# Splitting the first tile's V groups between tile 1's top-k and tile 2's recurrence, and keeping four groups of each later tile for the query

## The chip, the cores and the metric

One core of a Trainium2 chip runs the whole program. The metric is the device time of one execution in microseconds (us); lower is better. Everything is f32.

## What is computed

One step of a streaming encoder layer, for 64 sample tokens with a cache and for 16 meta tokens and 512 prompt tokens. A mixer (forgetting attention with 8 heads beside an HGRN2 recurrence with 4 heads) is followed by an output projection and a residual, and then by PEER, a retrieval of single-neuron experts, which is where this case plays:

```
q = (xb @ w_query).reshape(T, PEER_HEADS, 2, PEER_HALF)
s = jnp.einsum('thcd,hcnd->thcn', q, sub_keys)
...
top_s, top_j = lax.top_k(cand, PEER_TOPK)
eidx = jnp.take_along_axis(cidx, top_j, axis=-1)
gate = jax.nn.softmax(top_s.astype(jnp.float32), axis=-1).astype(xb.dtype)
act = jax.nn.gelu(jnp.einsum('thkd,td->thk', expert_u[eidx], xb), approximate=False)
return jnp.einsum('thk,thkd->td', gate * act, expert_v[eidx])
```

Each token takes 8 x 16 = 128 experts. For each, a row of 1024 numbers is fetched from `expert_u` and one from `expert_v`, by index, so the rows come by gathers. Over all tokens these are most of the bytes that the program reads.

## The kernel before, in words

**Tiles.** The tokens form five tiles: tile 0 holds the sample and meta tokens, tiles 1 to 4 hold 128 prompt tokens each. Per tile the engines go through the same stages: the mixer's eight attention heads (places `head0` to `head7`), the recurrence (`levels`, `masks`, `gram0` to `gram3`), the norm of its output and the transposes of that, the output projection with weights streamed through a small ring (`streamed`, PE L1230 into PB), x1 and its RMS norm (DVE L1556 to L1561, semaphore `h2_ready`), the transposes of the normalised rows (PE L1241), the query (its resident half PE L1251, its streamed half PE L1230 into PA), the query's transposes (L1263), the scores (L1272, semaphore `ps_done`) and the top-k on DVE (L1577 to L1634), whose last result for the gathers is the index tile (L1630).

**Expert rows.** The experts that tile t-1 has chosen are fetched and used while tile t goes through its stages. POOL issues the gathers: 128 rows by 1024 f32 each, 512 KB, one gather for each of a tile's 128 columns of U (L589) and of V (L595); tile 0 has 64 columns. DVE consumes a U gather with one dot (L1384). PE consumes four V gathers as a group (`weighted_quads`, L1041), with diagonals of the gates that ACT makes (`diagonals`, L817); the sums gather in the PSUM tile PD. After a tile's last V group ACT copies PD to SBUF (L914, semaphore `y_part_ready`), and SP stores the copy to `y_dram` (L548).

**The order of the work around the change.** Tables say at which place of a tile how many dots and groups stand: `DOT_PLACES` gives DVE's dots (8 at `start`, 8 in each head, and so on, 12 at `out`, 25 at `rows`), `LEFT_PLACES` the groups that were left of the tile before the last, `NEXT_PLACES` the groups of the last tile that run in the top-k (`top`). From these tables one list, `order`, is built, in which the groups of a place are spread evenly among its dots. POOL issues the gathers in this order, and each goes to the next of 17 slots of a ring in SBUF: gather n waits in `slot_free` until the consumer of gather n-17 has finished, whether that is a dot or a group. PE, DVE and ACT each run through their own program in order. A group waits for its four gathers and its diagonals, and everything behind it on PE waits with it.

In PE's program the call for the place `rows` stands between the streamed output projection and the wait for `h2_ready`; the call for `pq0` stands between the two halves of the query. Before the change no table gives these two places a group. On ACT, `diagonals(t, "rows")` stands before the evacuation of the transposed rows (L926), and the three evacuations L926, the two of the query (the second L932) and those of its transposes (the first L937) follow each other.

`FIRST_NEXT` says how many groups of tile 0 (16 in all) run in tile 1's top-k: 16 before.

Of the kernel before, what the change touches and what calls it, by code (L numbers as in the profile page):

```python
# [25 lines left out]
ACT = mybir.ActivationFunctionType  # L26
# [11 lines left out]
HEADS = 8  # L38
# [45 lines left out]
    ("out", 12), ("rows", 25)]  # L84
LEFT_PLACES = [("start", 1)] + [(f"head{h}", 1) for h in range(HEADS)] + [
    ("levels", 3), ("masks", 3), ("gram1", 2), ("gram2", 2)]
NEXT_PLACES = [("top", 13)]

FIRST_NEXT = 16

# [23 lines left out]
def build(nc, x_prompt, x_sample, cache_kt, cache_v, cache_logf, state_hgrn, meta_tokens, w_in,  # L114
# [4 lines left out]
    with ExitStack() as ctx:  # L119
# [168 lines left out]
        def ends_before(t):  # L288
            return sum(len(ends(i)) for i in range(t))
# [56 lines left out]
        def values_before(t):  # L346

            return SLOTS // 2 + SLOTS * (t - 1) if t else 0
# [6 lines left out]
        for t in range(1, TILES):  # L355
# [6 lines left out]
            if t == 1:  # L362
                n_next = FIRST_NEXT * QUAD
            if t > 2:
                first, left, quads_before = values_before(t - 2) + n_next, SLOTS - n_next, 0
                of_tile = (values_before(t - 1) - first) // QUAD
                for place, quads in LEFT_PLACES:
                    taken = of_tile * quads_before * QUAD // left
                    quads_before += quads
                    values_at[t, place] = range(first + taken * QUAD, first + of_tile * quads_before * QUAD // left * QUAD)  # L370
                assert values_at[t, place].stop == values_before(t - 1)
# [13 lines left out]
        for t in range(1, TILES + 1):  # L385
            for place in [place for place, _ in DOT_PLACES + NEXT_PLACES] + ["end", "last", "rest"]:
                of_keys, of_values = dots_at.get((t, place), ()), values_at.get((t, place), ())
# [49 lines left out]
        def _(sp):  # L437
# [57 lines left out]
            for t in range(TILES):  # L495
# [45 lines left out]
                if t == 0:  # L541
                    sp.wait_ge(st_new, 1)
                    sp.dma_start(new_state_sample.rearrange("h k v -> k h v"),
                                 state[:, 1, :].rearrange("p (h v) -> p h v", h=HG)).then_inc(state_saved, 16)
                if t > 1:

                    sp.wait_ge(y_part_ready, t - 1)
                    sp.dma_start(y_dram[t - 2], h2[:, :]).then_inc(y_part_saved, 16)  # L548
                sp.wait_ge(x1_ready, t + 1)
# [6 lines left out]
                for c in range(DC + WO_RING, 2 * DC):  # L556
                    sp.wait_ge(wo_used, 2 * DC * t + c - WO_RING + 1)
                    load_w_out(c)
            sp.wait_ge(st_new, ends_before(TILES))
            sp.dma_start(new_state_prompt.rearrange("h k v -> k h v"),  # L560
# [157 lines left out]
        def _(eng):  # L718
# [121 lines left out]
            for t in range(TILES):  # L840
# [65 lines left out]
                for place in ("masks", "gram1", "gram2"):  # L906
                    diagonals(t, place)
                    item_evacs(t, place)
                if t > 1:

                    eng.wait_ge(v_free, values_before(t - 1))
                    if t > 2:
                        eng.wait_ge(y_part_saved, 16 * (t - 2))
                    eng.activation(h2[:, :], PD[:, :], ACT.Copy).then_inc(y_part_ready, 1)  # L914
                eng.wait_ge(ho_done, HG * (t + 1))
# [9 lines left out]
                eng.wait_ge(h2t_done, t + 1)  # L925
                eng.activation(rows_t[:, :], PA[:, :], ACT.Copy).then_inc(h2t_evac, 1)  # L926
                eng.wait_ge(pq_done, t + 1)
                nq = P if t else N_SAMPLE
                eng.activation(w1[0:nq, 0:D], PB[0:nq, :], ACT.Copy).then_inc(pq_evac, 1)
                diagonals(t, "pq0")  # L930
                eng.wait_ge(wo_used, 2 * DC * (t + 1))
                eng.activation(w1[0:nq, D:2 * D], PA[0:nq, :], ACT.Copy).then_inc(pq_evac, 1)  # L932
                diagonals(t, "pq1")
                for n, psum in enumerate((PB, PA)):

# [782 lines left out]
```

## Time and profile before

| | |
|---|---|
| runs | 2177.49, 2177.47, 2175.39 us; median 2177.47 us |
| the profiled execution | 2178.01 us, its span 2175.9 us |
| busy share of the span | PE 56%, DVE 58%, POOL 54%, PE weight loads 25%, ACT 17% |
| DMA | 722 MB in all, mean 332 GB/s |
| dots, L1384 | 576, mean 1217 ns |
| gathers of U and of V | 576 each, POOL busy 947 and 993 ns on one; 9.7 and 10.2 us from issue to landing (medians) |
| loads of w_out and of the streamed half of the query | 40 each, 512 KB each |

A row of a timeline names the start, the duration, the engine, the line, the operation, output and input by the program's names, the shape and how many instructions are merged; in brackets stands how long the engine was idle just before, and what ended that. PE takes an f32 product in several passes, so a group of 8 products appears as x16. A window row gives its length and the busy time of each engine, then the clock granted to TensorE as a share of full speed, the DMA share and GB/s.

### The profile page before, as it was taken

The numbers are of one execution on the slowest core, as the hardware profiler recorded it, in microseconds if no ns is written. First come the engines' busy times: TensorE is split into PE (matmuls) and PEld (weight loads), VectorE is DVE, ScalarE is ACT, GpSimd is POOL, SyncE is SP. The second block draws the span as 40 slices with busy tenths as digits, with TensorE's granted clock in tenths as the row PEclk, the third lists the DMA queues.
The fourth block names the chain that finished last, engine by engine and source line by source line (L and its number), as shares of the span: only waits on it lengthen the run. The fifth ranks groups of instructions, "written<-read, shape, count | busy, mean of one in ns | idle before, by whom it ended". The sixth has DMA issues, their size and how long they took to land.

```text
span 2175.9 us, 15704 instructions
## 1 busy us (share of the span) xinstructions
PE 1216.6 (56%) x4932; PEld 541.1 (25%) x4932; DVE 1261.5 (58%) x2795; ACT 374.3 (17%) x1034; POOL 1174.1 (54%) x1197
## 2 busy tenths in 40 slices
PE   5898778474885335853455574445667322223454
PEld 2544343233331233411222231122332000000110
DVE  3344430876485997776664678667477665555001
ACT  1221211011031011211121121112113100001211
POOL 3012110241457763577767457776745767777773
PEclk9798889785898557866567796666778656555887
DMA  9211274484899998999999999999999999999997
GB/s 338 94 59 39 77 275 133 164 302 162 343 372 379 410 380 321 371 361 410 409 389 403 410 384 371 410 409 395 408 411 349 375 409 409 409 409 409 411 409 295
DMA packets 204306, 722.04 MB, mean 332 GB/s; under 512 B 23248, under 2 KB 25536, under 8 KB 203072
## 3 DMA queue, kind: packets, MB, share of 16 engines
q0 software_dynamic: 171168, 624.01, 73.7%
q1 hardware_dynamic: 33056, 97.03, 12.1%
q8 instruction: 40, 0.66, 0.1%
q14 instruction: 42, 0.34, 0.0%
HBM read 704.71 MB, written 15.70 MB: 331 GB/s over the span
## 4 chain that ended last, share of the span: by engine, by line
PE 25%; DMA 24%; DVE 16%; POOL 14%; issue 5%; ACT 4%; DVEq 0%; POOLq 0%; ACTq 0%
DMA arena<-peer_expert_v,idx_v 16%; POOL arena L595 10%; DVE arena L1384 7%; PE PD L1041 6%; DMA arena<-peer_expert_u,idx_all 5%; POOL arena L589 4%; PE PB L1251 4%; PE PD L963 3%; PE PB L1230 3%; PE PA L1230 2%; DMA lev<-w_out 2%; PE PA L1181 2%; DMA lev<-peer_w_query 2%; DVE w L1521 1%; DVE lev L1501 1%
## 5 line engine op out<-in xcount | busy, mean ns | idle before, releaser
L589 POOL DMA_INDIRECT arena<-peer_expert_u,idx_all x576 | 545.5, 947 | 462.5 <-DVE arena L1384 218.7
L1384 DVE SCALAR_TENSOR_TENSOR arena<-arena,PC 128x1024 f32<-128x1024 f32 x576 | 675.5, 1217 | 149.7 <-DMA arena<-peer_expert_u,idx_all 143.8
L595 POOL DMA_INDIRECT arena<-peer_expert_v,idx_v x576 | 571.8, 993 | 252.0 <-issue 145.4
L1041 PE MATMUL PD<-arena,diag_v 128*32 128x512 f32 x1792 | 362.4, 887 | 516.5 <-DMA arena<-peer_expert_v,idx_v 490.7
L1041 PEld LDWEIGHTS PD<-arena,diag_v 128*32 128x32 f32 x1792 | 79.9, 141 | 758.8 <-issue 758.8
L817 ACT ACTIVATE diag_v<-consts,gate_all 128x32 f32<-128x32 f32 x576 | 138.1, 310 | 585.7 <-PE PD L1041 462.2
L963 PE MATMUL PD<-arena 128*128 128x512 f32 x384 | 175.8, 613 | 0.0
L1041 PE MATMUL PA<-arena,diag_v 128*32 128x512 f32 x512 | 87.0, 813 | 78.2 <-DMA arena<-peer_expert_v,idx_v 78.2
L1230 PE MATMUL PB<-lev,rows_t 128*128 128x512 f32 x160 | 86.6, 700 | 18.1 <-DMA lev<-w_out 12.4
L963 PEld LDWEIGHTS PD<-arena 128*128 128x128 f32 x384 | 74.0, 197 | 86.4 <-issue 85.9
L1449 DVE TENSOR_TENSOR PA<-PA,consts 128x128 f32<-128x128 f32 (+4 forms) x56 | 14.0, 250 | 139.1 <-PE PA L1099 138.8
L1251 PE MATMUL PB<-arena,rows_t 128*128 128x512 f32 (+1 forms) x160 | 82.4, 680 | 5.6 <-ACT rows_t L926 5.6
L1118 PE MATMUL PB<-v_pr,w 128*128 128x64 f32 (+1 forms) x224 | 49.2, 361 | 57.1 <-ACT w L876 57.1
L1644 DVE TENSOR_TENSOR lev<-lev,PD 128x1024 f32<-128x1024 f32 x1 | 1.2, 1222 | 127.6 <-PE PA L1041 127.6
L1230 PE MATMUL PA<-lev,rows_t 128*128 128x512 f32 (+1 forms) x160 | 72.4, 600 | 4.9 <-DMA lev<-peer_w_query 4.9
L857 ACT ACTIVATE w<-PA,small 64x576 f32<-64x576 f32 (+5 forms) x48 | 25.3, 527 | 286.4 <-DVE small L1452 280.0
L1519 DVE TENSOR_TENSOR w<-PA,level_masks 128x1024 f32<-128x1024 f32 (+1 forms) x18 | 21.8, 1210 | 78.8 <-PE PA L1182 78.8
L1118 PEld LDWEIGHTS PB<-v_pr,w 128*128 128x128 f32 (+1 forms) x224 | 41.0, 253 | 90.5 <-ACT w L876 61.9
L1181 PE MATMUL PA<-lev 128*128 128x128 f32 x248 | 47.2, 364 | 23.5 <-DVE w L1521 23.5
L1041 PEld LDWEIGHTS PA<-arena,diag_v 128*32 128x32 f32 x512 | 18.8, 133 | 147.2 <-issue 147.2
L648 POOL DMA_DIRECT2D arena<-w_in x4 | 3.6, 901 | 92.5 <-PE PD L963 92.5
L1181 PEld LDWEIGHTS PA<-lev 128*128 128x128 f32 x248 | 43.6, 270 | 34.5 <-issue 23.3
(271 smaller groups left out, 1509.9 us busy)
## 6 DMA issues: line engine op xcount, KB each, us to landing
lev<-w_out SPq DMA_DIRECT2D x40, 512.0 KB, 9.2
lev<-peer_w_query SPq DMA_DIRECT2D x40, 512.0 KB, 7.8
arena<-w_in SPq DMA_DIRECT2D x8, 2048.0 KB, 14.2
arena<-peer_expert_u,idx_all POOLq DMA_INDIRECT x576, 9.7
arena<-peer_expert_v,idx_v POOLq DMA_INDIRECT x576, 10.2
arena<-w_in POOLq DMA_DIRECT2D x4, 2048.0 KB, 8.5
act<-staged SPq DMA_DIRECT2D x4, 1796.0 KB, 7.2
staged<-arena POOLq DMA_DIRECT2D x5, 1024.0 KB, 5.6
```

Source lines behind the costliest of these rows:

```text
L589: pool.indirect_dma_start(slot, None, peer_expert_u[0], bass.IndirectOffsetOnAxis(ap=idx_all[:, k:k + 1], axis=0)).then_inc(arrived, 16)
L595: pool.indirect_dma_start(slot, None, peer_expert_v[0], bass.IndirectOffsetOnAxis(ap=idx_v[:, k:k + 1], axis=0)).then_inc(arrived, 16)
L817: return eng.activation(diag_v[:, at * STRIP:(at + 1) * STRIP], consts[:, C_FOLD:C_FOLD + STRIP], ACT.Copy, scale=gate_all[:, k:k + 1])
L857: eng.activation(w1[0:m, D * (a % 2):D * (a % 2) + n], score_psum(a, n)[0:m, :], ACT.Exp, bias=negmax[0:m, h:h + 1], accum_out=psums[0:m, ...
L963: last = pe.matmul(out, x[:, c * P:(c + 1) * P], weights[:, c, :], start=(c == 0), stop=(c == DC - 1))
L1041: ins = pe.matmul(psum[c * STRIP:(c + 1) * STRIP, half * 512:(half + 1) * 512], diag_v[:, at * STRIP:(at + 1) * STRIP], ring[slot_of[v_pla ...
L1118: last = pe.matmul(attended(t)[0:m, h * HD:(h + 1) * HD], w2[0:k, at:at + m], value_rows(t, q0, i, k, h // (HEADS // KV_HEADS)), start=(i ...
L1181: pe.matmul(psum[:, l * P:(l + 1) * P], both, both, start=True, stop=True)
L1230: last = pe.matmul(out[:, half * 512:(half + 1) * 512], rows_t[:, c % DC * P:c % DC * P + n], w_out_sb[:, slot, half * 512:(half + 1) * 51 ...
L1251: last = pe.matmul(PB[0:nq, half * 512:half * 512 + 512], rows_t[:, c * P:c * P + nq], w_query_sb[:, c, half * 512:half * 512 + 512], star ...
L1384: eng.scalar_tensor_tensor(out=slot, in0=slot, scalar=1.0, in1=h2_dots[:, :], op0=ALU.mult, op1=ALU.mult, accum_out=out).then_inc(free, 1)
L1519: link(eng.tensor_tensor(masked[:, c0:D], gram_psum(t, h)[:, c0:D], level_masks[:, c0:D], ALU.mult))
```

## The change

Tile 0's V groups are divided: ten run in tile 1's top-k, six at four places of tile 2's recurrence. In tiles 3 and 4 the odd heads lose their V group; two groups go to `rows` and two to `pq0`. The place `pq0` enters the list of places from which the gathers' order is built, between `rows` and `top`. On ACT the diagonals of `pq0` come before the wait for the query, and the copy of PD moves from the end of the grams to behind the second evacuation of the query. On SP the store of the copy moves from before the store of x1 to the end of the tile's loop.

```diff
-LEFT_PLACES = [("start", 1)] + [(f"head{h}", 1) for h in range(HEADS)] + [
-    ("levels", 3), ("masks", 3), ("gram1", 2), ("gram2", 2)]
+LEFT_PLACES = [("start", 1)] + [(f"head{h}", 1) for h in range(0, HEADS, 2)] + [
+    ("levels", 3), ("masks", 3), ("gram1", 2), ("gram2", 2), ("rows", 2), ("pq0", 2)]
 NEXT_PLACES = [("top", 13)]
 
-FIRST_NEXT = 16
+FIRST_NEXT = 10
+FIRST_LEFT_PLACES = [("levels", 2), ("masks", 2), ("gram1", 1), ("gram2", 1)]
...
-            if t > 2:
-                first, left, quads_before = values_before(t - 2) + n_next, SLOTS - n_next, 0
+            if t > 1:
+                first = values_before(t - 2) + (n_next if t > 2 else FIRST_NEXT * QUAD)
+                places = LEFT_PLACES if t > 2 else FIRST_LEFT_PLACES
+                left, quads_before = sum(quads for _, quads in places) * QUAD, 0
                 of_tile = (values_before(t - 1) - first) // QUAD
-                for place, quads in LEFT_PLACES:
+                for place, quads in places:
...
-            for place in [place for place, _ in DOT_PLACES + NEXT_PLACES] + ["end", "last", "rest"]:
+            for place in [place for place, _ in DOT_PLACES + [("pq0", 0)] + NEXT_PLACES] + ["end", "last", "rest"]:
...
-                if t > 1:
-
-                    sp.wait_ge(y_part_ready, t - 1)
-                    sp.dma_start(y_dram[t - 2], h2[:, :]).then_inc(y_part_saved, 16)
                 sp.wait_ge(x1_ready, t + 1)
...
                     load_w_out(c)
+                if t > 1:
+
+                    sp.wait_ge(y_part_ready, t - 1)
+                    sp.dma_start(y_dram[t - 2], h2[:, :]).then_inc(y_part_saved, 16)
...
-                if t > 1:
-
-                    eng.wait_ge(v_free, values_before(t - 1))
-                    if t > 2:
-                        eng.wait_ge(y_part_saved, 16 * (t - 2))
-                    eng.activation(h2[:, :], PD[:, :], ACT.Copy).then_inc(y_part_ready, 1)
                 eng.wait_ge(ho_done, HG * (t + 1))
...
+                diagonals(t, "pq0")
                 eng.wait_ge(pq_done, t + 1)
                 nq = P if t else N_SAMPLE
                 eng.activation(w1[0:nq, 0:D], PB[0:nq, :], ACT.Copy).then_inc(pq_evac, 1)
-                diagonals(t, "pq0")
                 eng.wait_ge(wo_used, 2 * DC * (t + 1))
                 eng.activation(w1[0:nq, D:2 * D], PA[0:nq, :], ACT.Copy).then_inc(pq_evac, 1)
                 diagonals(t, "pq1")
+                if t > 1:
+
+                    eng.wait_ge(v_free, values_before(t - 1))
+                    if t > 2:
+                        eng.wait_ge(y_part_saved, 16 * (t - 2))
+                    eng.activation(h2[:, :], PD[:, :], ACT.Copy).then_inc(y_part_ready, 1)
```

The first place is POOL's queue from the first tile's gathers on: tile 0's U (64) and V, then tile 1's U in tile 2. Before:

```order
L589 DMA arena<-peer_expert_u,idx_all 128x1024 x64
L595 DMA arena<-peer_expert_v,idx_v 128x1024 x64
L589 DMA arena<-peer_expert_u,idx_all 128x1024 x128
L595 DMA arena<-peer_expert_v,idx_v 128x1024 x52
L589 DMA arena<-peer_expert_u,idx_all 128x1024 x8
```

And with the change:

```order
L592 DMA arena<-peer_expert_u,idx_all 128x1024 x64
L598 DMA arena<-peer_expert_v,idx_v 128x1024 x40
L592 DMA arena<-peer_expert_u,idx_all 128x1024 x76
L598 DMA arena<-peer_expert_v,idx_v 128x1024 x4
L592 DMA arena<-peer_expert_u,idx_all 128x1024 x2
L598 DMA arena<-peer_expert_v,idx_v 128x1024 x4
L592 DMA arena<-peer_expert_u,idx_all 128x1024 x3
L598 DMA arena<-peer_expert_v,idx_v 128x1024 x4
L592 DMA arena<-peer_expert_u,idx_all 128x1024 x2
L598 DMA arena<-peer_expert_v,idx_v 128x1024 x4
L592 DMA arena<-peer_expert_u,idx_all 128x1024 x4
L598 DMA arena<-peer_expert_v,idx_v 128x1024 x4
```

Tile 1's U gathers now stand behind 40 V gathers of tile 0 instead of 64, and the other 24 come in fours behind 76 of them.

The second place is POOL's queue from tile 3's last two gram groups to the start of the next tile. Before:

```order
L595 DMA arena<-peer_expert_v,idx_v 128x1024 x4
L589 DMA arena<-peer_expert_u,idx_all 128x1024
L595 DMA arena<-peer_expert_v,idx_v 128x1024 x4
L589 DMA arena<-peer_expert_u,idx_all 128x1024 x39
L595 DMA arena<-peer_expert_v,idx_v 128x1024 x52
L589 DMA arena<-peer_expert_u,idx_all 128x1024 x8
```

And with the change:

```order
L598 DMA arena<-peer_expert_v,idx_v 128x1024 x4
L592 DMA arena<-peer_expert_u,idx_all 128x1024
L598 DMA arena<-peer_expert_v,idx_v 128x1024 x4
L592 DMA arena<-peer_expert_u,idx_all 128x1024 x26
L598 DMA arena<-peer_expert_v,idx_v 128x1024 x4
L592 DMA arena<-peer_expert_u,idx_all 128x1024 x13
L598 DMA arena<-peer_expert_v,idx_v 128x1024 x64
L592 DMA arena<-peer_expert_u,idx_all 128x1024 x8
```

The first `rows` group has moved in behind 26 of the 39 U gathers; the second (4), the two of `pq0` (8) and those of the top-k (52) make up the 64.

The third place is PE in the same tile, from the output projection to the top-k's groups. Before:

```order
L1230 MATMUL PB<-lev,rows_t 128x512 x16
L1241 MATMUL PA<-consts,rows 128x128 x8
L1251 MATMUL PB<-arena,rows_t 128x512 x16
L1230 MATMUL PA<-lev,rows_t 128x512 x16
L1263 MATMUL PB<-consts,w 128x128 x8
```

And with the change:

```order
L1233 MATMUL PB<-lev,rows_t 128x512 x16
L1044 MATMUL PD<-arena,diag_v 32x512 x16
L1244 MATMUL PA<-consts,rows 128x128 x8
L1254 MATMUL PB<-arena,rows_t 128x512 x16
L1044 MATMUL PD<-arena,diag_v 32x512 x16
L1233 MATMUL PA<-lev,rows_t 128x512 x16
L1266 MATMUL PB<-consts,w 128x128 x8
```

Two groups of eight products each stand ahead of the transposes of the normalised rows, and two more between the halves of the query.

## Rows read from the trace of the kernel before

**Rows 1.** The page: GB/s moved in each of 40 slices of the span

```profile
GB/s 338 94 59 39 77 275 133 164 302 162 343 372 379 410 380 321 371 361 410 409 389 403 410 384 371 410 409 395 408 411 349 375 409 409 409 409 409 411 409 295
```

**Rows 2.** Windows: tile 2's grams, tile 3's heads and levels, tile 3's top-k

```profile
820.00:830.00 10.00, 5.46 (x30) 5.08 (x29) 7.61 (x8) 0.00 (x0) 2.83 (x3) 0.80 0.61 179
1060.00:1070.00 10.00, 1.82 (x12) 0.60 (x16) 8.54 (x16) 1.50 (x8) 7.56 (x9) 0.65 1.02 408
1140.00:1150.00 10.00, 1.09 (x4) 0.71 (x4) 9.12 (x22) 1.30 (x5) 7.80 (x8) 0.50 0.97 364
1290.00:1300.00 10.00, 7.28 (x60) 1.93 (x52) 9.82 (x67) 3.83 (x16) 5.79 (x7) 0.92 0.80 272
```

**Rows 3.** Timeline of PE, tile 1's top-k: the tenth and the sixteenth group

```profile
648.87 3.63 PE L1041 MATMUL PD<-arena,diag_v 128*32 128x512 f32 x16 [1.49 <-DMA arena<-peer_expert_v,idx_v]
...
684.67 3.63 PE L1041 MATMUL PD<-arena,diag_v 128*32 128x512 f32 x16 [1.49 <-DMA arena<-peer_expert_v,idx_v]
```

**Rows 4.** Timeline of DVE, tile 1's first dot; tile 1's top-k to tile 2's x1

```profile
417.64 1.22 DVE L1384 SCALAR_TENSOR_TENSOR arena<-arena,PC 128x1024 f32<-128x1024 f32 x1 [2.90 <-DMA arena<-peer_expert_u,idx_all]
...
664.67 0.23 DVE L1630 CAST idx_all<-lev 128x128 int32<-128x128 f32 x1
...
690.97 1.20 DVE L1384 SCALAR_TENSOR_TENSOR arena<-arena,PC 128x1024 f32<-128x1024 f32 x1
...
780.12 0.20 DVE L1459 RECIPROCAL small<-small 128x8 f32<-128x8 f32 x1
...
830.99 1.22 DVE L1384 SCALAR_TENSOR_TENSOR arena<-arena,PC 128x1024 f32<-128x1024 f32 x1
...
862.91 1.22 DVE L1556 TENSOR_TENSOR w<-w,PB 128x1024 f32<-128x1024 f32 x1 [7.79 <-PE PB L1230]
```

**Rows 5.** Timeline of PE, two neighbouring groups in tile 3's heads

```profile
1052.82 3.56 PE L1041 MATMUL PD<-arena,diag_v 128*32 128x512 f32 x16 [7.34 <-DMA arena<-peer_expert_v,idx_v]
1068.18 3.64 PE L1041 MATMUL PD<-arena,diag_v 128*32 128x512 f32 x16 [9.47 <-DMA arena<-peer_expert_v,idx_v]
```

**Rows 6.** Timeline of DVE, tile 3 from its third gram to its top-k

```profile
1200.44 1.22 DVE L1384 SCALAR_TENSOR_TENSOR arena<-arena,PC 128x1024 f32<-128x1024 f32 x1
...
1237.44 1.22 DVE L1556 TENSOR_TENSOR w<-w,PB 128x1024 f32<-128x1024 f32 x1 [13.61 <-PE PB L1230]
...
1243.87 1.21 DVE L1384 SCALAR_TENSOR_TENSOR arena<-arena,PC 128x1024 f32<-128x1024 f32 x1
...
1284.52 1.68 DVE L1577 MAX8 lev<-PB 128x8 f32<-128x128 f32 x8 [0.69 <-PE PA L1272]
```

**Rows 7.** Timeline of PE: tile 3's last groups, the transposes in tiles 3 and 4

```profile
1184.39 1.92 PE L1041 MATMUL PD<-arena,diag_v 128*32 128x512 f32 x16 [2.05 <-DMA arena<-peer_expert_v,idx_v]
1190.80 3.64 PE L1041 MATMUL PD<-arena,diag_v 128*32 128x512 f32 x16 [4.48 <-DMA arena<-peer_expert_v,idx_v]
...
1244.01 1.97 PE L1241 MATMUL PA<-consts,rows 128*128 128x128 f32 x8 [6.61 <-DVE rows L1561]
...
1615.22 1.97 PE L1241 MATMUL PA<-consts,rows 128*128 128x128 f32 x8 [6.61 <-DVE rows L1561]
```

**Rows 8.** Timeline of POOL: tile 1's first gather; the 47th behind tile 3's grams

```profile
413.23 1.04 POOL L589 DMA_INDIRECT arena<-peer_expert_u,idx_all  x1 [97.99 <-DVE idx_all L1630]
...
1264.11 0.95 POOL L595 DMA_INDIRECT arena<-peer_expert_v,idx_v  x1 [0.30 <-issue]
```

**Rows 9.** The gathers' line L595 in the window 1264 to 1265

```profile
L595 POOL DMA_INDIRECT arena<-peer_expert_v,idx_v x1: 949/949/949, 1264.1 to 1264.1; - x1
...
DMA to landing us min/median/max: 14.5/14.5/14.5
```

**Rows 10.** Timeline of SP's queue in tile 3: y store, last query loads

```profile
1237.80 0.43 SPq L548 DMA_DIRECT2D y_dram<-h  x1
...
1264.62 3.76 SPq L525 DMA_DIRECT2D lev<-peer_w_query  x3
```

**Rows 11.** Timeline of ACT, tile 3: the copy of the V sums

```profile
1194.55 1.02 ACT L914 ACTIVATE h<-PD 128x1024 f32<-128x1024 f32 x1 [13.69 <-PE PD L1041]
```

## The prediction, made before the changed kernel was run

> **What bounds the kernel now.** The page first: from the eleventh of its 40 slices on the 16 DMA engines move 321 to 411 GB/s up to the last slice, in most of them over 380 [rows 1]. The windows say where that holds. In the heads of a later tile the DMA share is 1.02 at 408 GB/s; it falls in tile 2's grams (0.61, 179 GB/s), a little in tile 3's levels (0.97, 364 GB/s) and in a top-k (0.80, 272 GB/s) [rows 2]. A gather is 128 rows of 1024 f32, 524 KB, so 1.28 us at 409 GB/s. In the heads of tile 3 PE's V groups start 15.36 us apart, and the one before which it idled 9.47 us waited for its V rows [rows 5]: a head's 8 U and 4 V gathers, 12 x 1.28 = 15.4. There the byte stream is the bound. Around the query it isn't: PE stands there in a fixed chain (x1 on DVE, transposes of the normalised rows, query, scores, top-k), and the next tile's gathers start only when the top-k has ended. So two prices count: 1.28 us for each gather taken from a head, and what is put into that chain.
>
> The trace's 409 GB/s stands against the Trainium skill, "DMA: Bandwidth & Descriptors", section "Where 436 GB/s comes from", which holds that about 358 GB/s per core binds a transfer from HBM to SBUF. By that estimate a gather costs 1.46 us, and sixteen fewer are worth 23.4 us instead of 20.4; the two later tiles together would be 6 us better than in the sum below. The measured rate decides, and the sum goes by it.
>
> **The change part by part. First split.** In tile 1's top-k PE's tenth group of V starts at 648.87 and takes 3.63, so it ends at 652.5; the sixteenth ends at 684.67 + 3.63 = 688.3 [rows 3]. The indices are ready at 664.67 + 0.23 = 664.9, yet the first dot of tile 2 comes at 690.97 [rows 4], since its gathers queue behind all 64 V gathers on POOL and in the ring. With ten groups the ring is free at 664.9, as it was in the tile before: gather at 413.23 [rows 8], first dot at 417.64 [rows 4], 4.4 later. So the first dot comes at about 669.6. From there 72 dots (start and eight heads) are fed at 1.28: 669.6 + 92.1 = 761.7 against 780.12 [rows 4], 18.4 earlier. Then it is given back: up to tile 2's last group there are 17 U and 24 V gathers, 41 x 1.28 = 52.5, where so far this stretch left DMA half idle [rows 2]. The last group starts at about 813, and the third gram's dot follows as in tile 3 (1190.80 to 1200.44, 9.6 [rows 6, 7]): 822.6 against 830.99, 8.4 left. From that dot to x1 took 862.91 - 830.99 = 31.9 in tile 2 [rows 4], but 37.0 in tile 3 (1237.44 - 1200.44 [rows 6]), where the V groups had kept DMA full; I expect 37.0 now, leaving 3.3. I take **-3**; ends -10 (x1 keeps 31.9, a little more overlap) and +1 (all given back and a copy too many, below).
>
> **Heads of tiles 3 and 4.** Four heads lose a group: 16 gathers x 1.28 = **-20.4** a tile. DVE covers a head's eight dots in 8 x 1.22 = 9.8, under the 10.2 that eight gathers take, so the whole gain is real. In tile 3 the short lull in the levels goes too (10 us at 0.97 and a stretch before it): **-2.5**; tile 4 has no such lull.
>
> **The "rows" groups.** On PE two groups now stand between the streamed w_out and the transposes of the normalised rows, which waited only for DVE and began at 1244.01 [rows 7]. When can these groups run? On POOL the first comes after 26 U gathers behind the last gram group, the second after 13 more. The ring has 17 slots: gathers 32 to 43 behind the grams wait for the dots of U gathers 15 to 26, which are "rows" dots, and DVE does these only after x1 and the norm, from 1243.87 [rows 6]. Twelve dots at 1.22 end at 1258.5, and the second group's gathers, 44 to 47, issue behind that. In the trace of before the 47th is a V gather of the same place in POOL's queue: issued at 1264.11 [rows 8], landed 14.5 later [rows 9], 1278.6. Between them SP issued three streamed query loads, 512 KB each [rows 10]; PE hasn't reached them in the changed order, so 3 x 1.28 = 3.8 falls away, and the y store at 1237.80 [rows 10], 1.3, is now later. That gives 1273.5. The group's matmuls take 1.92 to 3.64 [rows 7]; behind a long wait I take 3.5: the transposes start at 1277, **+32.9**. The ends: landing in 4.4, as quickly as the first gather of a tile, gives 1264.1 + 4.4 + 3.5 = 1272.0, +28.0; 14.5 as it stands gives 1282.1, +38.1. I take the middle, since DMA is still full there. DVE's dots go on meanwhile, so they are done by the time of the scores and hide nothing: the top-k waits for the scores at 1284.52 [rows 6], which move with the transposes. The first "rows" group costs nothing by itself; the second outlasts it.
>
> By the Trainium skill, "DMA: Bandwidth & Descriptors", section "Anatomy of one DMA", such a transfer lasts about 2.0 us and its bytes at 436 GB/s, 3.2 us as an estimate; with it the wait would be +26.8. The 14.5 us beside a full stream and the 4.4 on a quiet one both speak against using it here.
>
> **The "pq0" groups.** Two groups between the resident and the streamed half of the query, at the shorter of their two durations, 1.92 [rows 7]: **+3.8** a tile. Their gathers are the eight behind the second "rows" group and have the first half of the query to land; if they come late, PE waits, and that is within the upper end.
>
> **Copy and store.** The copy of the finished V sums, 1.02 [rows 11], leaves the end of the grams, where ACT waited anyway, and now stands between the second evacuation of the query and that of its transposes: **+1.0** in each tile from 2 on (tile 2's is in the first term). The y store on SP comes after the tile's last weight load; nobody on SP waits behind it, 0. The diagonals of "pq0" run while PE does the query, 0.
>
> **The sum.** Tile 3: 32.9 + 3.8 + 1.0 - 20.4 - 2.5 = +14.8. Tile 4 repeats the pattern (its transposes began at 1615.22, also 6.61 behind the norm [rows 7]) without the lull: +17.3. With -3: **+29**. The profiled execution took 2178.0, 0.5 over the median of 2177.5; on the median the change gives 2206.6, so **2207**. With all ends: from -10 + 9.9 + 12.4 = +12 to +1 + 20.0 + 22.5 = +43.5.
>
> **The rivals.** *The groups are there in time* (other side): if the second group lands before PE has done the first, only 4.8 a tile is paid and the heads' gain stays: -3 - 18.1 - 15.6 = -37, 2141. It decides at a wait of 18 us per tile before the transposes: 2 x 18 + 9.6 - 40.8 - 2.5 - 3 is about nothing. For it speaks that everything upstream is 20 us earlier; against it that twelve dots alone, 14.6 us, stand between the norm and the gathers, and a landing and the matmuls come after. 10%.
>
> *The first split carries through*: the 18.4 at the end of tile 2's heads stays, if the 24 V gathers fit beside the grams. Then 29 - 15.4 = +14, 2191. For it: the half-empty DMA in rows 2. Against: 41 gathers need 52.5 us, and 780.12 to 830.99 is 50.9. 12%.
>
> *The heads don't shrink*: if something other than bytes paces them, -20.4 falls away in both tiles: +70, 2247. Against: PE's idle time there ends on V rows every time, at full DMA. 6%.
>
> *Only bytes count*: the change moves the same gathers, and DMA is nearly always full; what the heads gain, the tail takes, 2177. Against: DMA will stand idle while PE waits, the ring blocks and the next indices are missing. 4%.
>
> **How the numbers follow.** The forecast has 68%. The range must leave out two in ten: I leave out the first rival, the third and the far end of the forecast, and keep the second: 2186 to 2227. About 0.2% (4.4 us) is what a measurement of this kernel can tell from no change. Faster by more than that: 0.10 (first rival). Within: 0.04 (the last). Slower: 0.86 (forecast, second, third).
>
> **What would show it.** Right: in tiles 3 and 4 odd heads of 10 to 11 us; PE idle 20 us or more on V rows ahead of the transposes of the normalised rows, these 28 to 38 later against the last gram group than now; a first dot of tile 2 near 670 and its x1 only a few us earlier. Wrong: that idle time under 18 us in both tiles, or tile 2's x1 more than 10 earlier.

## The result, and the profile after

The changed kernel takes **2205.36 us** (median of 4 runs, 2204.69 to 2205.94); the kernel before took 2177.48 on the same chip (4 runs, 2175.39 to 2179.11). The ratio is 1.0126, with a 95% interval of 1.0113 to 1.0140: 27.9 us slower, inside the range, 1.6 under the forecast of 2207. The profiled execution took 2205.03, 27.0 more than the profiled one of before, and the sum below is made on these two.

Where the 27 us came from is read off DVE's and PE's timelines. Each time is counted from the moment at which the tile before has its indices (DVE L1630 before, L1633 after):

| us from the indices | tile 2 before | after | tile 3 before | after | tile 4 before | after |
|---|---|---|---|---|---|---|
| end of the heads | 115.5 | 100.6 | 148.2 | 132.1 | 149.4 | 134.2 |
| x1 | 198.2 | 198.1 | 269.4 | 243.5 | 267.5 | 246.1 |
| transposes of the normalised rows | 204.8 | 204.6 | 276.0 | 286.1 | 274.0 | 286.4 |
| top-k starts | 246.6 | 245.7 | 316.5 | 329.7 | 314.9 | 329.5 |
| next indices | 303.4 | 302.3 | 373.1 | 386.4 | 371.6 | 386.1 |

The last row gives -1.1, +13.3 and +14.5; the tail after tile 4's indices gives +0.3. So each of the later tiles wins 21 to 26 us up to x1 and loses 34 to 36 between x1 and the transposes.

The page after, the GB/s of its 40 slices (before: [rows 1]). Two dents are deeper, 269 in the 24th slice (384 before) and 251 in the 31st (349 before). They hold the second half of the query and the start of the top-k in tiles 3 and 4:

```profile
GB/s 334 93 58 58 57 286 122 185 285 191 342 279 349 409 409 411 381 373 409 409 399 410 410 269 369 409 409 401 410 410 251 371 409 409 409 410 409 411 409 284
```

Tile 2, DVE's timeline (before: [rows 4]): the first dot, the end of the heads, the first dot of the last gram (`gram3`; 830.99 before) and x1.

```profile
669.54 1.22 DVE L1387 SCALAR_TENSOR_TENSOR arena<-arena,PC 128x1024 f32<-128x1024 f32 x1 [2.77 <-DMA arena<-peer_expert_u,idx_all]
...
765.24 0.20 DVE L1462 RECIPROCAL small<-small 128x8 f32<-128x8 f32 x1
...
826.36 1.22 DVE L1387 SCALAR_TENSOR_TENSOR arena<-arena,PC 128x1024 f32<-128x1024 f32 x1
...
862.66 1.22 DVE L1559 TENSOR_TENSOR w<-w,PB 128x1024 f32<-128x1024 f32 x1 [12.95 <-PE PB L1233]
```

The first dot is 21 us earlier, x1 is where it was. The windows (columns as ahead of the prediction) say why. Before, DMA is nearly full ahead of tile 2's first dots and a third or more under its 409 GB/s in the grams:

```profile
640.00:660.00 20.00, 14.64 (x60) 3.92 (x56) 19.59 (x34) 4.27 (x16) 16.34 (x13) 0.92 0.97 363
660.00:680.00 20.00, 14.15 (x51) 3.74 (x53) 4.61 (x19) 4.57 (x14) 15.12 (x17) 0.83 0.99 372
800.00:820.00 20.00, 10.99 (x52) 10.67 (x53) 17.09 (x26) 1.51 (x2) 6.50 (x7) 0.67 0.72 269
820.00:840.00 20.00, 8.39 (x42) 7.71 (x41) 14.86 (x24) 3.57 (x5) 4.71 (x5) 0.76 0.72 236
```

After, it is the other way round:

```profile
640.00:660.00 20.00, 11.19 (x56) 3.88 (x52) 19.59 (x36) 4.59 (x8) 2.87 (x4) 0.93 0.40 159
660.00:680.00 20.00, 2.15 (x4) 1.17 (x4) 13.81 (x37) 0.00 (x0) 11.27 (x12) 0.50 0.64 226
800.00:820.00 20.00, 16.69 (x96) 10.00 (x94) 13.76 (x14) 1.07 (x4) 13.47 (x15) 0.91 1.03 409
820.00:840.00 20.00, 8.14 (x47) 5.92 (x44) 17.46 (x32) 5.48 (x7) 11.99 (x14) 0.69 1.03 409
```

Tile 3, PE's timeline: two groups of the heads, then from the end of the output projection through the query (before: [rows 5, 7]).

```profile
1056.07 3.64 PE L1044 MATMUL PD<-arena,diag_v 128*32 128x512 f32 x16 [11.84 <-DMA arena<-peer_expert_v,idx_v]
1081.67 3.64 PE L1044 MATMUL PD<-arena,diag_v 128*32 128x512 f32 x16 [15.14 <-DMA arena<-peer_expert_v,idx_v]
...
1203.35 7.09 PE L1233 MATMUL PB<-lev,rows_t 128*128 128x512 f32 x12 [4.22 <-DMA lev<-w_out]
1227.74 3.27 PE L1044 MATMUL PD<-arena,diag_v 128*32 128x512 f32 x16 [17.30 <-DMA arena<-peer_expert_v,idx_v]
1249.46 3.64 PE L1044 MATMUL PD<-arena,diag_v 128*32 128x512 f32 x16 [18.45 <-DMA arena<-peer_expert_v,idx_v]
1253.04 1.74 PE L1244 MATMUL PA<-consts,rows 128*128 128x128 f32 x8
1255.89 14.00 PE L1254 MATMUL PB<-arena,rows_t 128*128 128x512 f32 x32 [1.11 <-ACT rows_t L923]
1269.82 3.64 PE L1044 MATMUL PD<-arena,diag_v 128*32 128x512 f32 x32
```

Two heads now take 25.6 us, which is 10.24 + 15.36. Ahead of the transposes PE stands idle twice on V rows, 17.30 and 18.45, while the normalised rows are ready from 1217 on:

```profile
1215.70 1.28 DVE L1564 SCALAR_TENSOR_TENSOR rows<-w,small 128x1024 f32<-128x1024 f32 x1
...
1295.31 0.29 DVE L1404 TENSOR_TENSOR dots_all<-dots_all,gate_all 128x128 f32<-128x128 f32 x1 [49.78 <-ACT dots_all L840]
1296.66 1.68 DVE L1580 MAX8 lev<-PB 128x8 f32<-128x128 f32 x8 [1.06 <-PE PA L1275]
```

DVE has done its dots early and then idles 49.78 us; the row of 1295.31 is the end of that idle time, and the next is the top-k. The two groups' gathers, by the gathers' line in their windows, the first group and then the second. Between them stands SP's row in the first group's wait, five loads of the streamed query:

```profile
L598 POOL DMA_INDIRECT arena<-peer_expert_v,idx_v x4: 937/940/947, 1194.6 to 1198.4; - x4
...
DMA to landing us min/median/max: 29.0/29.1/29.1
...
1197.44 13.35 SPq L528 DMA_DIRECT2D lev<-peer_w_query  x5
...
L598 POOL DMA_INDIRECT arena<-peer_expert_v,idx_v x4: 937/937/947, 1233.3 to 1237.1; - x4
...
DMA to landing us min/median/max: 12.0/12.1/12.1
```

### The profile page after: what moved, and what is told of

Same layout as the page of the kernel before. It is cut to its first block, busy times and chain, and to the rows that moved or that the text cites. A ratio compares the mean times of both kernels' runs of the same rounds, so it can differ in the third digit from the quotient of the medians.

```text
span 2202.8 us, 15704 instructions
## 1 busy us (share of the span) xinstructions
PE 1213.7 (55%) x4932; PEld 535.3 (24%) x4932; DVE 1262.8 (57%) x2795; ACT 372.8 (17%) x1034; POOL 1167.7 (53%) x1197
## 4 chain that ended last, share of the span: by engine, by line
DMA 26%; PE 25%; DVE 20%; POOL 10%; issue 5%; ACT 3%; DVEq 0%; POOLq 0%; ACTq 0%
DMA arena<-peer_expert_v,idx_v 15%; DMA arena<-peer_expert_u,idx_all 7%; DVE arena L1387 6%; POOL arena L598 6%; PE PD L1044 5%; POOL arena L592 5%; PE PB L1254 3%; PE PD L966 3%; PE PB L1233 3%; DMA lev<-w_out 2%; PE PA L1233 2%; DMA lev<-peer_w_query 2%; PE PA L1184 1%; PE PA L1044 1%; DVE w L1524 1%
## 5 line engine op out<-in xcount | busy, mean ns | idle before, releaser
L1387 DVE SCALAR_TENSOR_TENSOR arena<-arena,PC 128x1024 f32<-128x1024 f32 x576 | 677.7, 1217 | 158.8 <-DMA arena<-peer_expert_u,idx_all 151.8
L1044 PE MATMUL PA<-arena,diag_v 128*32 128x512 f32 x512 | 93.3, 863 | 73.9 <-DMA arena<-peer_expert_v,idx_v 73.9
L1254 PE MATMUL PB<-arena,rows_t 128*128 128x512 f32 (+1 forms) x160 | 76.7, 641 | 5.6 <-ACT rows_t L923 5.6
L1102 PE MATMUL PA<-k_pr,qa 128*16 128x16 f32 (+5 forms) x96 | 39.8, 515 | 34.3 <-issue 34.3
```

The source lines that it names most:

```text
L1044: ins = pe.matmul(psum[c * STRIP:(c + 1) * STRIP, half * 512:(half + 1) * 512], diag_v[:, at * STRIP:(at + 1) * STRIP], ring[slot_of[v_pla ...
L1102: last = pe.matmul(score_psum(a, n)[0:m, k0:k1], qa[:, h * P + q0:h * P + q0 + m], keys[:, h, k0:k1], start=True, stop=True)
L1254: last = pe.matmul(PB[0:nq, half * 512:half * 512 + 512], rows_t[:, c * P:c * P + nq], w_query_sb[:, c, half * 512:half * 512 + 512], star ...
L1387: eng.scalar_tensor_tensor(out=slot, in0=slot, scalar=1.0, in1=h2_dots[:, :], op0=ALU.mult, op1=ALU.mult, accum_out=out).then_inc(free, 1)
```

## The experiments

Each kernel ran beside the kernel before on the same chip, and a ratio is to that. Diffs are against the changed kernel unless something else is said. A difference between two experiments is one of medians from different chips, on which the kernel before took 2176.7 to 2178.4.

**Queue alone: the rows groups' gathers ahead of the rows dots.** Every engine's program but POOL's stays.

```diff
+                if place == "rows":
+                    for n in of_values:
+                        v_place[n] = len(order)
+                        order.append((t, None, n))
+                    of_values = ()
                 quads = len(of_values) // QUAD
```

> As the changed kernel, but the 8 gathers of the two rows groups stand in front of the 25 U gathers of the rows dots instead of among them; PE's, DVE's and ACT's programs are the same. Theory (what delays the transposes is the place of the groups in the queue of gathers): the transposes come within 8 us of the norm in tiles 3 and 4, about 30 earlier than in the changed kernel; then the pq0 groups wait, since their gathers are still the 48th to 55th behind the grams, which land at 1254 to 1260 in the changed kernel, so pq0 ends at about 1263 instead of 1273.4 and the top-k comes 10 earlier per tile: 2185. Rival, bytes alone decide (DMA is full from the heads to the transposes, so gathers put forward only push back the weights and x1): x1 comes 10 us later (8 gathers x 1.28) in each tile and the sum stays at 2200 to 2207. Rival, the transposes' delay is all there is: 30 a tile, 2145.

One run, so without an interval: 2177.1, 28 under the changed kernel. In tile 3 the transposes come 4.9 us behind the end of the norm instead of 36.1, 31 earlier as expected, and x1 is not later (242.9 from the indices against 243.5), so "bytes alone" falls. Then the pq0 groups wait, as expected, though the time was better than 2185:

```profile
1217.02 1.09 PE L1249 MATMUL PA<-consts,rows 128*128 128x128 f32 x8
1219.22 14.00 PE L1259 MATMUL PB<-arena,rows_t 128*128 128x512 f32 x32 [1.11 <-ACT rows_t L928]
1250.26 3.51 PE L1049 MATMUL PD<-arena,diag_v 128*32 128x512 f32 x16 [17.04 <-DMA arena<-peer_expert_v,idx_v]
```

The wait has moved behind the first half of the query, 17.04 us. It is the place in the queue of gathers that makes it.

**Queue alone: all four groups' gathers ahead.** The gathers of pq0 follow those of rows, 16 in a row ahead of the 25 U gathers.

```diff
+                if place == "rows":
+                    for n in [*of_values, *values_at.get((t, "pq0"), ())]:
+                        v_place[n] = len(order)
+                        order.append((t, None, n))
+                if place in ("rows", "pq0"):
+                    of_values = ()
                 quads = len(of_values) // QUAD
```

> As the changed kernel, but the gathers of the rows groups and of the pq0 groups, 16 in all, stand in front of the 25 U gathers of the rows dots. Theory: no group waits long in the query, and the U gathers, now 16 places later, still end by about 1262 to 1266, near the scores; the top-k of tiles 3 and 4 comes 25 to 30 earlier than in the changed kernel: 2145 to 2160, faster than both kernels. Rival, bytes alone: x1 up to 20 later per tile, 2185 to 2205. Rival, the ring: 16 V gathers fill 16 of 17 slots until PE has reached pq0, the U gathers stop behind them, DMA idles, and the dots become what the top-k waits for: 2165 to 2180.

2171.8, ratio 0.9977 (0.9961 to 0.9992). The third case holds: no group waits in the query, but the V gathers fill the ring and the U gathers stop behind them. In tile 3 POOL's timeline shows it idle for 10.90 us until PE has run a pq0 group:

```profile
1239.47 0.94 POOL L598 DMA_INDIRECT arena<-peer_expert_u,idx_all  x1 [10.90 <-PE PD L1050]
```

The window of that stretch has DMA down to 258 GB/s:

```profile
1230.00:1240.00 10.00, 10.00 (x46) 3.86 (x48) 9.50 (x16) 1.03 (x1) 0.53 (x1) 1.00 0.65 258
```

And in DVE's timeline the last dot starts at 1275.06, 10.6 behind the end of the scores (1264.5), so the top-k at 1276.95 has waited for the dots:

```profile
1275.06 1.22 DVE L1393 SCALAR_TENSOR_TENSOR arena<-arena,PC 128x1024 f32<-128x1024 f32 x1 [1.74 <-DMA arena<-peer_expert_u,idx_all]
```

**PE alone: only the first rows group ahead of the transposes.** The order of gathers stays the change's; PE runs the second rows group and the two of pq0 behind the streamed half of the query, with pq0's diagonals there on ACT.

```diff
-                weighted_quads(PD, t, "rows")
+                weighted_quads(PD, t, "rows", slice(0, 1))
...
-                weighted_quads(PD, t, "pq0")
...
+                weighted_quads(PD, t, "rows", slice(1, 2))
+                weighted_quads(PD, t, "pq0")
                 weighted_quads(PD, t, "pq1")
```

> The changed kernel with its order of gathers; on PE only the first rows group stays ahead of the transposes, the second and the two of pq0 stand behind the streamed half of the query. Theory (the second group's gathers, behind the rows dots in the ring, make most of the wait): in the changed kernel the first group's rows landed at about 1227.5 in tile 3, so the transposes come at about 1231 instead of 1253, the other three groups' rows have landed (by 1260) when PE gets to them at about 1263, and they cost 7 to 9; the top-k comes 14 to 18 earlier in both tiles: 2168 to 2178. Rival, the first group's wait is the whole cost and the second's only the rest of the same byte stream: the transposes move but the three groups wait as long behind the query, 2195 to 2205.

2161.6, ratio 0.9926 (0.9899 to 0.9952), 44 under the changed kernel and better than expected. PE in tile 3:

```profile
1225.86 3.64 PE L1044 MATMUL PD<-arena,diag_v 128*32 128x512 f32 x16 [15.21 <-DMA arena<-peer_expert_v,idx_v]
1229.43 1.97 PE L1244 MATMUL PA<-consts,rows 128*128 128x128 f32 x8
...
1262.01 1.92 PE L1044 MATMUL PD<-arena,diag_v 128*32 128x512 f32 x16
1264.13 3.64 PE L1044 MATMUL PD<-arena,diag_v 128*32 128x512 f32 x32 [0.19 <-ACT diag_v L820]
```

The first group still waits 15.21, and the transposes come 12 us behind the end of the norm. The other three groups run without a wait for rows and cost 5.8. The second group's gathers, needed 31 us later than in the changed kernel, cost PE no wait.

**Nothing ahead of the transposes.**

```diff
-    ("levels", 3), ("masks", 3), ("gram1", 2), ("gram2", 2), ("rows", 2), ("pq0", 2)]
+    ("levels", 3), ("masks", 3), ("gram1", 2), ("gram2", 2), ("pq1", 4)]
...
-            for place in [place for place, _ in DOT_PLACES + [("pq0", 0)] + NEXT_PLACES] + ["end", "last", "rest"]:
+            for place in [place for place, _ in DOT_PLACES + [("pq1", 0)] + NEXT_PLACES] + ["end", "last", "rest"]:
```

> As the changed kernel, but the four groups of tiles 3 and 4 stand behind the streamed half of the query (place pq1) and none ahead of the transposes. Theory: the transposes follow the norm at once as before (6.6 behind it), at about 1217 in tile 3; PE reaches pq1 at about 1250 and waits there for the 40th to 55th gather behind the grams, which land by about 1260; the scores come about 20 earlier than in the changed kernel in both tiles: 2160 to 2170. Rival, bytes alone: 2200 to 2207. Rival, a wait in the query costs as much wherever it stands (the groups' gathers are paced by the dots): 2195 to 2205.

2156.0, ratio 0.9904 (0.9879 to 0.9930): 49 under the changed kernel and 21 under the kernel before, a little better than expected. The transposes follow the end of the norm at once again. The four groups wait for diagonals and for the last rows and cost 15 us (PE's streamed half ends at 1251.6, the query's transposes begin at 1266.4), and the top-k of tile 3 starts 306.3 from the indices, 23 earlier than with the change:

```profile
1253.68 7.05 PE L1044 MATMUL PD<-arena,diag_v 128*32 128x512 f32 x48 [2.05 <-ACT diag_v L820]
1263.66 2.79 PE L1044 MATMUL PD<-arena,diag_v 128*32 128x512 f32 x16 [2.92 <-DMA arena<-peer_expert_v,idx_v]
```

DMA is now full through the query and into the top-k, where the kernel before left it at 272 [rows 2]:

```profile
1240.00:1260.00 20.00, 16.44 (x66) 5.77 (x68) 5.05 (x10) 4.63 (x17) 9.12 (x11) 0.91 1.03 410
1280.00:1300.00 20.00, 11.01 (x64) 2.33 (x56) 19.72 (x108) 4.53 (x20) 15.39 (x15) 0.79 1.02 409
```

**The first split with the moves, the later tiles as before.** 

```diff
-LEFT_PLACES = [("start", 1)] + [(f"head{h}", 1) for h in range(0, HEADS, 2)] + [
-    ("levels", 3), ("masks", 3), ("gram1", 2), ("gram2", 2), ("rows", 2), ("pq0", 2)]
+LEFT_PLACES = [("start", 1)] + [(f"head{h}", 1) for h in range(HEADS)] + [
+    ("levels", 3), ("masks", 3), ("gram1", 2), ("gram2", 2)]
```

> Tile 0's groups are split as in the change, and ACT's copy and SP's store are moved; tiles 3 and 4 have their eight head groups back and none at rows or pq0. Theory (a gather costs 1.28 us wherever DMA is full; the 27 us of the change come from the two groups ahead of the transposes): tile 2's top-k starts 1 us earlier, as in the changed kernel (910.3 against 911.3), tiles 3 and 4 pay only about 0.8 each for the copy: 2178, between 2175 and 2180. Rival, the split itself costs or gives something that the later tiles hide in the changed kernel: outside 2173 to 2183.

2182.4, ratio 1.0026 (1.0013 to 1.0039): dearer than expected, so the two parts of it were run alone.

**The moves alone.** The edit above, and:

```diff
-FIRST_NEXT = 10
-FIRST_LEFT_PLACES = [("levels", 2), ("masks", 2), ("gram1", 1), ("gram2", 1)]
+FIRST_NEXT = 16
+FIRST_LEFT_PLACES = []
...
```

> The tables of the kernel before (16 groups of tile 0 in tile 1's top-k, all head groups, none at rows or pq0), with only ACT's copy behind the second evacuation of the query and SP's store at the end of the loop. Theory of the prediction: the copy costs up to 1.0 in tiles 2 to 4, the store nothing: 0 to +3 against before. Rival A, for the 5.5 us that the split with the moves cost in the first experiments: the moves cost them, +4 to +6.

2183.6, ratio 1.0028 (1.0017 to 1.0040): rival A.

**The split alone.** Against the kernel before, with the change's loop that places these groups:

```diff
-FIRST_NEXT = 16
+FIRST_NEXT = 10
+FIRST_LEFT_PLACES = [("levels", 2), ("masks", 2), ("gram1", 1), ("gram2", 1)]
```

> The kernel before with only tile 0's groups split (10 in tile 1's top-k, 6 in tile 2's recurrence); ACT's copy and SP's store where they were. Theory: tile 2 gives back what it gained, -3 to +1 against before. Rival B: the split costs what the first experiments showed, since tiles 3 and 4 then lose time in their levels: +2 to +5.

2177.9, ratio 0.9993 (0.9983 to 1.0004): the split is worth nothing that can be measured, and costs nothing.

**The store alone.** Against the kernel before:

```diff
-                if t > 1:
-
-                    sp.wait_ge(y_part_ready, t - 1)
-                    sp.dma_start(y_dram[t - 2], h2[:, :]).then_inc(y_part_saved, 16)
                 sp.wait_ge(x1_ready, t + 1)
...
                     load_w_out(c)
+                if t > 1:
+
+                    sp.wait_ge(y_part_ready, t - 1)
+                    sp.dma_start(y_dram[t - 2], h2[:, :]).then_inc(y_part_saved, 16)
```

> The kernel before with only SP's store of the V sums moved to the end of the tile's loop; ACT's copy stays behind the grams. If the store is the part of the moves that costs: +3 to +6 against before. Theory (nobody on SP waits behind it, and its 512 KB are moved either way): -1 to +1.

2176.8, ratio 1.0004 (0.9990 to 1.0017): the store's new place alone costs nothing. By subtraction the 6 us come with ACT's moved copy. The copy was not moved alone, though, and the late copy holds up SP: the store waits for it, and behind the store the load of `qa` for the next tile. SP in tile 3, here and then with both moves:

```profile
1263.05 0.43 SPq L558 DMA_DIRECT2D y_dram<-h  x1
1263.52 0.61 SPq L500 DMA_DIRECT2D qa<-sums_dram  x1
...
1278.78 0.33 SPq L561 DMA_DIRECT2D y_dram<-h  x1
1279.15 0.61 SPq L503 DMA_DIRECT2D qa<-sums_dram  x1
```

Counted from x1, that load comes 32.1 us later here and 43.6 with both moves. Whether the copy itself costs, or what it holds up, no run here separates.

**The copy later still.** The moves alone, with the copy behind both evacuations of the query's transposes, ahead of the gelu.

```diff
-                    eng.activation(h2[:, :], PD[:, :], ACT.Copy).then_inc(y_part_ready, 1)
                 for n, psum in enumerate((PB, PA)):
...
+                    eng.activation(h2[:, :], PD[:, :], ACT.Copy).then_inc(y_part_ready, 1)
                 if t:
                     gelu(t - 1)
```

> As the kernel with the moves alone, but ACT's copy stands behind both evacuations of the query's transposes instead of between the query's second evacuation and them. Theory (the copy costs because the scores wait for those evacuations): 2.5 to 5 less than with the moves alone, so 0 to +3 against before. If the cost of the moves lies elsewhere (the store, the heads or levels of the next tile): +4 to +6 as with the moves alone.

2185.0, ratio 1.0028 (1.0016 to 1.0040): the theory falls in part. From the transposes to the top-k it takes 40.3, 40.6 and 40.7 us in tiles 2 to 4, against 41.6, 41.5 and 41.3 with the moves alone: 0.6 to 1.2 a tile are gone there, though the three kernels with the copy behind the grams scatter from 40.4 to 41.8 in the same stretch. But the whole is no faster. In its profile, and in that of the moves alone, x1 of tiles 3 and 4 comes 270.7 to 271.6 from the indices, against 268.2 to 269.4 for tile 3 and 267.5 to 271.3 for tile 4 in the three kernels with the copy behind the grams. Single profiles of a stage scatter by as much in tile 4. How a late copy makes the next tile's mixer slower stays open.

**The first split, where bytes count.** Against the kernel with four groups behind the query, first all 16 groups of tile 0 in tile 1's top-k (`FIRST_NEXT = 16`, `FIRST_LEFT_PLACES` empty), and then 13:

```diff
-FIRST_NEXT = 10
-FIRST_LEFT_PLACES = [("levels", 2), ("masks", 2), ("gram1", 1), ("gram2", 1)]
+FIRST_NEXT = 13
+FIRST_LEFT_PLACES = [("levels", 1), ("masks", 1), ("gram1", 1)]
```

> As the kernel with four groups behind the query, but all 16 groups of tile 0 in tile 1's top-k, as before. Theory (the split only moves 24 gathers from one side of the indices to the other: DMA at 640 to 680 falls from 363-372 to 159-226 GB/s, at 800 to 840 it rises from 236-269 to 409): the same within 3 us, 2153 to 2160. Rival (with DMA full from tile 2's start to the end, bytes moved back behind the indices are paid for one for one): faster by up to 10, 2145 to 2152. Rival (the first dot 21 later is paid): slower by 10, 2165.

> As the kernel with four groups behind the query, but 13 groups of tile 0 in tile 1's top-k and 3 in tile 2's recurrence (levels, masks, gram1). If from tile 2 on only bytes count, 12 gathers more done before 680 are worth up to 12 x 1.28 = 15, less the few us by which the first dot comes later: 2143 to 2152. If tile 2 is bound by its own chain, the same as with 10 groups: 2153 to 2160.

With 16: 2156.0, ratio 0.9894 (0.9875 to 0.9912), the same as with 10. With 13: **2145.5**, ratio 0.9851 (0.9832 to 0.9870), the fastest kernel here, 32 us under the kernel before. Its windows have neither hole at full depth:

```profile
640.00:660.00 20.00, 12.15 (x52) 3.54 (x54) 19.34 (x32) 5.71 (x15) 16.06 (x12) 0.94 0.92 328
660.00:680.00 20.00, 11.27 (x46) 4.02 (x42) 10.58 (x21) 1.02 (x1) 15.02 (x16) 0.76 1.01 390
800.00:820.00 20.00, 13.98 (x76) 10.37 (x75) 17.23 (x21) 1.88 (x2) 10.30 (x11) 0.76 0.86 321
820.00:840.00 20.00, 12.21 (x26) 6.08 (x27) 17.94 (x35) 4.00 (x5) 9.23 (x10) 0.62 1.02 413
```

Tile 2's x1 comes 188.1 from the indices, 10.0 earlier than with 10 or 16 groups, which is about the whole gain. It stands in tile 2, ahead of every group that the change takes out of tiles 3 and 4. The kernel before was not run with 13 groups, so whether it would win the same is open.

**The fastest with the copy later.** The kernel with 13 groups, and the copy moved ahead of the gelu by the same edit as above.

> As the fastest kernel so far (four groups behind the query, 13 groups of tile 0 in tile 1's top-k), with ACT's copy behind the evacuations of the query's transposes. If the copy stands on the path: 1 to 3 less, 2142 to 2145. If DMA is full from tile 2 on and the bytes alone decide: the same within 2, 2144 to 2148.

2150.5, ratio 0.9866 (0.9847 to 0.9886): above both cases, and no better than with the copy between the evacuations; the intervals overlap.

## Why the prediction was right

The sum was +29, the two profiled executions differ by 27.0, and the forecast case is the one that came: its largest term, PE's wait for the second group ahead of the transposes, is there. That the sum is within 2 us is in part luck, since its terms miss by 1 to 4 us each, in both directions. Step by step:

- **The "rows" groups**: predicted +32.9 (28.0 to 38.1), measured from x1 to the transposes 42.6 instead of 6.6 in tile 3 and 40.3 instead of 6.6 in tile 4, +36.0 and +33.8. PE idles 35.8 us there in tile 3. The second group's gathers did issue behind the twelfth dot and landed 12 us later. That the place in the queue makes the wait is shown by the two runs that move only the queue or only PE's program. Two things stand in the trace that the prediction has not: from 1218.40 to 1233.35 POOL issued the twelve U gathers 1.25 us apart, slower than the dots (1.14 apart), so from there POOL's own pace, and not the dots', set the moment. And by the ring's rule, n-17, the second group's four slots are those of the first `rows` group and not of dots. That group ended at 1231.0, 2.3 us before the first of the second group's gathers, so it cost nothing here, but narrowly.
- **"The first rows group costs nothing by itself"**: wrong as a statement, without harm to the sum. Its gathers were issued ahead of x1 but took 29 us to land, and PE idled 17.30 for them. With that group alone ahead, the transposes still come 12 us late; with both, the second outlasts it, as predicted.
- **Heads**: predicted -22.9 in tile 3 up to x1 (with the lull in the levels) and -20.4 in tile 4; measured -25.9 and -21.4. The lull in tile 3's levels is gone: 399 and 409 GB/s from 1120 to 1160. The rival that the heads don't shrink falls.
- **pq0 and the copy**: predicted +4.8 a tile, measured from the transposes to the top-k +3.1 and +2.1. The groups took 3.6 for two, and the copy delayed the evacuations behind it by 0.9. But the resident half of the query took 14.00 instead of 15.79; the granted clock at its start was 1.00 instead of 0.50 (last section).
- **First split**: predicted -3, measured -1.1 in the profiles and nothing by the run alone. The first dot came as worked out (669.5 against 669.6), and so did the last stretch, 36.3 us instead of 37.0 from `gram3`'s first dot to x1. (That dot is the one of the rows 830.99 and 1200.44, which the prediction calls the third gram's; it is the fourth's.) What was mis-sized is the feed of the heads: the first six dots, out of an empty ring, took 9.2 us instead of 6.4, 2.8 of the 3.5 by which the heads were late: they ended at 765.24 and not at 761.7. From there the loss was kept: `gram3`'s dot came at 826.36, 3.8 behind the 822.6. The sum for the last group is off by itself as well, since 761.7 + 52.5 is 814.2 and not 813; it started at 817.55. The rival that the 18.4 carries through falls: of the 14.9 that the heads ended earlier, 0.3 were left at x1, with DMA full at 409 GB/s from 800 to 840.
- **The copy, again**: "+1.0 in each tile from 2 on", 3 in all; the two moves together measure about 6. Of these, 0.6 to 1.2 a tile may stand where the prediction put them. Whether the changed kernel pays the rest in its tiles 3 and 4 can't be read from the terms, which scatter by as much.
- **The store**: 0 predicted, 0 measured where it moves alone. Its reason, that nobody on SP waits behind it, is not what the trace shows: the load of `qa` does, and in the changed kernel the store waits for the late copy until 1291.78 in tile 3 (1237.80 before [rows 10]).

The rivals that ended faster were wrong about the change, but not about the idea. Taking four groups out of the heads is worth its 21 to 26 us, and a kernel that puts them behind the query keeps some half of that: 10.0 to 10.3 us a tile against the kernel before.

## What to carry to other kernels

In a ring filled in one fixed order, work is paid for at the latest place where its data must be there: look up which gather it is in the queue and what must be consumed ahead of it, before you call an idle slot of an engine free. Groups called ahead of the transposes cost 35 us here; behind the first half of the query PE waited 17 for them; behind the second half three of them cost 6, and all four 15. And how much work to move across a boundary is worth a run at a value between the ends: with four groups behind the query the split of the first tile gave the same time at 10 and at 16 groups and 10 us less at 13, where DMA had work on both sides of the indices.

## What the runs showed of the hardware that was not expected

Gathers of the same 512 KB took very different times from issue to landing. The first of tile 2 took 4.4 us to the start of its dot at 669.54 (issued at 665.10, with DMA quiet). The second `rows` group's took 12 us with nothing but gathers moving, at 409 GB/s. The first `rows` group's took 29 us; from 1195 to 1227 SP's loads and stores moved 5.99 of the 13.17 MB. By the Trainium skill, "DMA: Bandwidth & Descriptors", section "Anatomy of one DMA", 2.0 us and the bytes at 436 GB/s would make 3.2 us, as an estimate. The quiet gather is the only one near that; the others took about four and nine times that estimate.

TensorE's granted clock stood at 0.50 (1.2 GHz) in the last part of the wait, and at 1.00 (2.4 GHz) from 1255 on, when a group and the transposes had run:

```profile
1249.00:1252.00 3.00, 2.54 (x13) 0.69 (x16) 0.00 (x0) 0.00 (x0) 2.14 (x3) 0.50 1.03 411
1252.00:1255.00 3.00, 2.78 (x16) 1.50 (x8) 0.00 (x0) 0.19 (x1) 2.34 (x3) 0.60 1.02 404
1255.00:1258.00 3.00, 2.11 (x5) 1.06 (x6) 0.00 (x0) 2.52 (x9) 2.37 (x3) 1.00 1.02 408
```

In the kernel before the query began at 0.50, with only the transposes ahead of it since a wait of 6.61 [rows 7], and its resident half took 1.8 us longer (PE's row, then two windows):

```profile
1247.09 15.79 PE L1251 MATMUL PB<-arena,rows_t 128*128 128x512 f32 x32 [1.11 <-ACT rows_t L926]
...
1246.00:1249.00 3.00, 1.91 (x3) 0.88 (x4) 3.00 (x7) 1.02 (x1) 2.19 (x3) 0.50 1.03 412
1249.00:1252.00 3.00, 3.00 (x7) 1.25 (x6) 3.00 (x7) 0.00 (x0) 2.29 (x3) 0.71 1.03 419
```
